# Forgetting attention: the gate projection's blocks issued in two halves, their eviction moved within DVE's order

**Trace summary.** The page is one execution under the profiler, slowest core; times in us unless marked ns, Lnnn a source line. Parts: engine busy times, 40 slices in busy tenths (PEclk is TensorE's granted clock), DMA queues, the critical chain, the costliest instruction groups (busy, mean ns, idle before and its releaser), DMA issues.

```text
span 1373.1 us, 30059 instructions
## 1 busy us (share of the span) xinstructions
PE 1327.1 (97%) x12384; PEld 1265.6 (92%) x12384; DVE 995.9 (73%) x1636; ACT 774.8 (56%) x1353; POOL 116.3 (8%) x151
## 2 busy tenths in 40 slices
PE   7999999999999999999997999999999998999998
PEld 7998979889989999989995999999999788999986
DVE  5769998969876665584998768776575655887754
ACT  5596775559555444464669654444455555644443
POOL 3000000000002110000103002221000100122100
PEclk9999998999999999999999999999999999999999
DMA  7734611223636555545663355555565611555561
GB/s 237 212 117 155 185 64 34 76 83 104 204 124 191 183 189 190 181 146 155 200 214 94 107 184 164 185 183 190 174 180 182 187 62 62 184 184 183 172 211 62
DMA packets 197810, 212.70 MB, mean 155 GB/s; under 512 B 8972, under 2 KB 186924, under 8 KB 197564
## 3 DMA queue, kind: packets, MB, share of 16 engines
q1 hardware_dynamic: 195132, 201.46, 45.7%
q0 software_dynamic: 2464, 9.52, 2.4%
q10 hardware_dynamic: 96, 0.02, 0.0%
HBM read 209.33 MB, written 1.65 MB: 154 GB/s over the span
## 4 chain that ended last, share of the span: by engine, by line
PE 89%; DVE 6%; ACT 3%; issue 1%; DMA 0%; SPq 0%; DVEq 0%; ACTq 0%
PE pb L473 21%; PE pb L474 21%; PE pb L475 21%; PE pb L2428 2%; PE pb L2752 1%; PE pb L2753 1%; PE pb L2754 1%; PE pb L2264 1%; PE pb L2253 1%; PE pb L2372 1%; PE pb L2373 1%; PE pb L2374 1%; DVE pj L1690 1%; ACT pj L1299 1%; DVE w_lo L517 1%
## 5 line engine op out<-in xcount | busy, mean ns | idle before, releaser
L517 DVE TENSOR_TENSOR w_lo<-raw,w_hi 128x1024 fp32r<-128x1024 f32 (+2 forms) x384 | 468.7, 1224 | 134.5 <-ACT w_hi L511 133.5
L511 ACT ACTIVATE w_hi<-raw 128x1024 fp32r<-128x1024 f32 (+2 forms) x384 | 396.5, 1041 | 280.3 <-PE pb L475 219.3
L473 PE MATMUL pb<-x_hi,w_hi 128*128 128x256 f32 x1848 | 526.0, 285 | 3.0 <-DVE w_lo L517 2.8
L474 PE MATMUL pb<-x_lo,w_hi 128*128 128x256 f32 x1848 | 523.2, 283 | 0.0
L475 PE MATMUL pb<-x_hi,w_lo 128*128 128x256 f32 x1848 | 523.1, 283 | 0.0
L473 PEld LDWEIGHTS pb<-x_hi,w_hi 128*128 128x128 f32 x1848 | 355.0, 192 | 6.0 <-DVE w_lo L517 3.9
L474 PEld LDWEIGHTS pb<-x_lo,w_hi 128*128 128x128 f32 x1848 | 354.9, 192 | 0.2
L475 PEld LDWEIGHTS pb<-x_hi,w_lo 128*128 128x128 f32 x1848 | 354.9, 192 | 0.0
L766 POOL TENSOR_TENSOR sub<-sub,rstd 128x256 f32<-128x256 f32 x66 | 71.8, 1102 | 574.1 <-ACT sub L1159 574.1
L473 PE MATMUL pb<-act_hi,w_hi 128*128 128x256 f32 x392 | 110.9, 283 | 0.0
L475 PE MATMUL pb<-act_hi,w_lo 128*128 128x256 f32 x392 | 110.9, 283 | 0.0
(11 more groups left out here) (369 smaller groups left out, 2290.2 us busy)
## 6 DMA issues: line engine op xcount, KB each, us to landing
raw<-in_ffn_w_up_dram SPq DMA_DIRECT2D x55, 1024.0 KB, 5.1
raw<-in_w_in_dram SPq DMA_DIRECT2D x28, 1024.0 KB, 5.2
raw<-in_ssd_w_in_dram SPq DMA_DIRECT2D x20, 1024.0 KB, 5.3
raw<-in_ffn_w_down_dram SPq DMA_DIRECT2D x16, 1024.0 KB, 5.1
raw<-in_fox_w_in_dram SPq DMA_DIRECT2D x16, 1024.0 KB, 5.7
raw<-in_ffn_w_down_dram SPq DMA_DIRECT2D x16, 896.0 KB, 5.0
raw<-in_ffn_w_gate_dram SPq DMA_DIRECT2D x11, 1024.0 KB, 5.3
raw<-in_ssd_w_out_dram SPq DMA_DIRECT2D x8, 1024.0 KB, 5.5
```

What stands on the lines that cost most here:

```text
L473: pe.matmul(o, w_hi[m][:, k, :], hi[:, k0 + k, :], start=first and k == 0, stop=False)
L474: pe.matmul(o, w_hi[m][:, k, :], lo[:, k0 + k, :], start=False, stop=False)
L511: act.activation(piece(ly, u, w_hi[m], nk, m), raw_piece(ly, u, s, nk, m), ACT.Copy).then_inc(sem("w_hi_ready"), 1)
L517: dve.tensor_tensor(piece(ly, u, w_lo[m], nk, m), raw_piece(ly, u, s, nk, m), piece(ly, u, w_hi[m], nk, m).bitcast(F32), ALU.subtract).the ...
```

**Timings so far.**

- median of 3 runs: 1375.15 us (1375.1 to 1375.48)
- profiled execution: 1374.88 us
- its span: 1373.1 us
- mean granted TensorE clock: 0.983
- TensorE busy: 1327.1 us (97%)
- DVE busy: 995.9 us (73%)
- ScalarE busy: 774.8 us (56%)
- chain that ended last: PE 89%, DVE 6%, ACT 3%, issue 1%

**Computes.**

```python
def fox_attention(h, w_in, b_f, q_norm_g, k_norm_g, w_out):
    proj = h @ w_in
    q = rmsnorm(proj[..., :FOX_D].reshape(bsz, s_len, FOX_HEADS, FOX_HEAD_DIM), q_norm_g)
    k = rmsnorm(proj[..., FOX_D:2 * FOX_D].reshape(bsz, s_len, FOX_HEADS, FOX_HEAD_DIM), k_norm_g)
    v = proj[..., 2 * FOX_D:3 * FOX_D].reshape(bsz, s_len, FOX_HEADS, FOX_HEAD_DIM)
    gate = proj[..., 3 * FOX_D:4 * FOX_D]
...
    for i in range(s_len // Q_BLOCK):
        qs, qe = i * Q_BLOCK, (i + 1) * Q_BLOCK
        sc = jnp.einsum('bhqd,bhkd->bhqk', q[:, :, qs:qe], k[:, :, :qe]).astype(jnp.float32) * scale
        sc = sc + cum[:, :, qs:qe, None] - cum[:, :, None, :qe]
        mask = (qs + jnp.arange(Q_BLOCK))[:, None] >= jnp.arange(qe)[None, :]
        p = jax.nn.softmax(jnp.where(mask, sc, -jnp.inf), axis=-1)
        outs.append(jnp.einsum('bhqk,bhkd->bhqd', p.astype(v.dtype), v[:, :, :qe]))
...
    return (o * jax.nn.sigmoid(gate)) @ w_out
```

**Patch.** In the even steps only the second half (k = 4 to 7) of a gate block is computed; its first half (k = 0 to 3) comes one step sooner, in the odd step before it, between the transposes and the value product. Block 0 keeps both halves in step 0. DVE evicts a block in the block's own even step, after that unit's maximum, and no longer in the odd step between mask and maximum. The instructions and their sizes stay the same.

```diff
--- before.py
+++ after.py
@@ -2168,13 +2168,13 @@
                         dve.wait_ge(sem("turned"), i - NS + 1)
                     tt(sc[s][:, :, 0:n], pb[i % 2][:, 0:2 * n].rearrange("p (h k) -> p h k", k=n),
                        key_bias[qc][:, heads[0]:heads[1] + 1:2, 0:n], ALU.add).then_inc(sem("masked"), 1)
-                if i % 2 and i < FOX_UNITS:
+                if i < FOX_UNITS:
+                    dve.wait_ge(sem("masked"), i + 1)
+                    dve.tensor_reduce(fox_stat[:, 0, x:x + 3:2], sc[s][:, :, 0:n], AX_X, ALU.max, negate=True).then_inc(sem("max_ready"), 1)
+                if i % 2 == 0 and i < FOX_UNITS:
                     j = i // 2
                     dve.wait_ge(sem("block_done"), L["fox_g"].item0 + j + 1 + BANKS)
                     tt(gate_t[:, j, :], pb[5][:, 0:T], rstd[:, :], ALU.mult).then_inc(sem("evac_done"), 1)
-                if i < FOX_UNITS:
-                    dve.wait_ge(sem("masked"), i + 1)
-                    dve.tensor_reduce(fox_stat[:, 0, x:x + 3:2], sc[s][:, :, 0:n], AX_X, ALU.max, negate=True).then_inc(sem("max_ready"), 1)
                 if i % 2 and i < FOX_UNITS:
                     fox_rest(i // 2 + LOOKAHEAD)
                 if i >= 7 and (i - 7) % O_GROUP == 0:
@@ -2671,6 +2671,20 @@
             pe.wait_ge(sem("evac_done"), L["fox_v"].evac0 + BANKS + M_PER_UNIT)
             pe.wait_ge(sem("qk_ready"), 2)
             gates = L["fox_g"]
+
+            def gate_tiles(j, first, last):
+
+                if first == 0:
+                    pe.wait_ge(sem("w_lo_ready"), gates.item0 + j + 1)
+                    pe.wait_ge(sem("evac_done"), gates.evac0 + BANKS + j)
+                w = j % M_PER_UNIT
+                for k in range(first, last):
+                    mm(pb[5][:, 0:T], w_hi[w][:, k, :], x_hi[:, k, :], start=k == 0, stop=False)
+                    mm(pb[5][:, 0:T], w_hi[w][:, k, :], x_lo[:, k, :], start=False, stop=False)
+                    ins = mm(pb[5][:, 0:T], w_lo[w][:, k, :], x_hi[:, k, :], start=False, stop=k == KC - 1)
+                if last == KC:
+                    ins.then_inc(sem("block_done"), 1)
+
             for i in range(FOX_UNITS + 3):
                 if i < FOX_UNITS:
 
@@ -2684,16 +2698,10 @@
                     ins.then_inc(sem("score_done"), 1)
                 if i == 0:
                     pe.wait_ge(sem("evac_done"), L["fox_v"].evac1 + BANKS)
+                if i == 0:
+                    gate_tiles(0, 0, KC // 2)
                 if i % 2 == 0 and i < FOX_UNITS:
-                    j = i // 2
-                    pe.wait_ge(sem("w_lo_ready"), gates.item0 + j + 1)
-                    pe.wait_ge(sem("evac_done"), gates.evac0 + BANKS + j)
-                    w = j % M_PER_UNIT
-                    for k in range(KC):
-                        mm(pb[5][:, 0:T], w_hi[w][:, k, :], x_hi[:, k, :], start=k == 0, stop=False)
-                        mm(pb[5][:, 0:T], w_hi[w][:, k, :], x_lo[:, k, :], start=False, stop=False)
-                        ins = mm(pb[5][:, 0:T], w_lo[w][:, k, :], x_hi[:, k, :], start=False, stop=k == KC - 1)
-                    ins.then_inc(sem("block_done"), 1)
+                    gate_tiles(i // 2, KC // 2, KC)
                 if 2 <= i < FOX_UNITS + 2:
                     j = i - 2
                     nb, s = j // O_GROUP % 2 + 1, j % NS
@@ -2704,6 +2712,8 @@
                         for b in range(nb):
                             ins = turn(pb[2 + j % 2][:, P * (nb * h + b):P * (nb * h + b) + P], sc[s][:, h, P * b:P * b + P])
                     ins.then_inc(sem("turned"), 1)
+                if i % 2 and i + 1 < FOX_UNITS:
+                    gate_tiles((i + 1) // 2, 0, KC // 2)
                 if i >= 3:
                     j = i - 3
                     q, r = divmod(j, O_GROUP)
```

**After the run.** New time over old: 0.9957, so close to no change.

| | before | after |
|---|---|---|
| median of 12 runs, same comparison | 1375.32 us (1368.38 to 1376.79) | 1367.72 us (1365.23 to 1373.14) |
| ratio after / before | | 0.9957 (95%: 0.9945 to 0.9969) |
| profiled span | 1373.1 us | 1367.6 us |
| mean granted clock | 0.983 | 0.988 |

The kernel is faster by 0.43%, which on 1375 us is 5.9 us. The page of the changed kernel; the third line is the granted clock in tenths over 40 slices.

A forecast was written before the change was run, and what follows sets the result against it. TensorE was taken to bound the stretch, losing time mainly in clock. The terms 3.4 + 0.9 + 0.5 = 4.8 us were kept as 4.5, since the tail's fall can move: 1370.6 us, range 1368.6 to 1374.5.

The forecast's parts named there:

- the one fall that was named: Mid-loop clock fall, about 1125.8 to 1132.6 us, TensorE at half rate for 6.8 us: expected to go.
- its largest term: Attention loop: no thin stretch left between gate blocks 1 to 7, so the first clock fall goes, 3.4 us.
- The tail keeps its fall: Loop's tail behind the last block: work unchanged, second fall near 1146.2 us stays, though it can begin in another place.
- The waits: TensorE in the loop: block 1's eviction wait goes, 0.9 us; short waits for ScalarE's copy covered, 0.5 us; longest, 1.4 us, stays.
- the eviction's move costs nothing: DVE in the loop: its eviction moves to a moment at which it would wait for scores anyway, at no cost.
- The way to the other side: Halves thin even steps: a fall stays in the loop, the tail's begins some 3.4 us earlier; about 1376 us.

**Why the direction was right and several of the steps were not.**

The prediction said: faster by 4.5 us, to 1370.6 us, with a range from 1368.6 to 1374.5. Measured were 1367.72 us beside a kernel before at 1375.32 us; the ratio 0.9957 (0.9945 to 0.9969) makes 5.9 us, and on the 1375.15 us from which the prediction started 1369.2 us. The direction and the one fall that was named came true. That the sum came near is in part luck: its largest term was too large, and a part of the gain as large came from what the sum put at nothing.

**The main cause: TensorE spends less time at half its clock.** In the profiles, 13.7 us of half rate within the attention loop and its tail went to none, and the stage from the first score to the up projection from 91.6 us to 84.8 us. Over the runs, lost clock (span x (1 - mean granted clock), of the whole execution) fell from 20.9 us to 14.9 us. A least-squares line through all 152 runs of the nine kernels of this study, with one slope for all and a level for each kernel, gives 0.58 us of time for each us of lost clock. By that line, an estimate, the 6.0 us are worth 3.5 us of the 5.6 us by which the means differ (against 60 runs of the kernel before; against the 12 of the first comparison it was 6.5 us), and 2.1 us remain at equal clock.

**The clock part has two sources, and the prediction saw one.** It held that the fall in the middle comes from the thin stretch of transposes and narrow products between two whole gate blocks, and that halves remove it. The runs bear this out: of the profiles of kernels with whole blocks four of five showed this fall, of those with halves none of four. That is one profile for each kernel, and the one with whole blocks, the eviction moved and 14 added matmuls had no fall there. But the prediction gave the step 3.4 us, the price of the one fall that the profile before showed, and this term was too large. Between whole and halved blocks, with the same eviction, lay 1.9 us, 1.9 us and 1.6 us, with 0, 7 and 14 matmuls added ahead of the first block; the mean is 1.8 us (+- 1.0), of which the line gives some 1.4 us to the clock. The fall lasted 6.8 us in one profile, 3.4 us in three and was missing in one; a profile shows one draw.

**The other source shows when matmuls are added, and its cause stays open.** With 14 matmuls (1.7 us of work) added ahead of the first block, the kernel before was not slower: 0.9991 of before (0.9978 to 1.0005), its lost clock 15.9 us where it had been 20.9. The whole change brings 5.6 us (+- 1.2) on the mean of the runs without added matmuls, and 1.2 us (+- 1.7) with the same 14 in both kernels. Moving the eviction alone brought 3.8 us (+- 1.5) without them and nothing (-0.4 +- 1.8) with them: its lost clock went up from 17.5 to 19.5 us while that of the kernel before went down. So by the same line some 2 us of the 5.6 us come from the eviction's move by way of the clock, and are gone with 14 more matmuls. The change was measured where the kernel before stood badly. Whether that is the place of the loop in time, or how far TensorE runs behind DVE and ScalarE, isn't shown: the added matmuls change both. Against the place in time alone speaks that in the same code ahead of the loop some falls lie at other places from profile to profile. And the size of the clock's share is uncertain, as the record of the clock can miss a part of a fall at the start of an execution; the times don't depend on that record.

**"The tail keeps its fall" wasn't borne out.** The prediction took the tail behind the last block as unchanged, its fall as given, and so its share of the gain as nothing. The changed kernel's profile had no fall there (granted clock 1.00 from 1140 to 1148 us), and with 14 added matmuls it had one of 3.4 us. With whole blocks two of five profiles had one, with halves one of four, so that the change can't be said to remove it. In the two profiles of before and after it counted: of the 6.8 us by which the stage is shorter, 4.1 us lie between the first score and the last block's end (53.6 us, now 49.5), 1.8 us between there and the output projection's first matmul (11.6 us, 1139.4 to 1151.0; now 9.8 us, 1136.5 to 1146.3), and 0.9 us between that and the up projection (26.4 us, now 25.5), as the output projection began at half rate before. The profile's 6.8 us and the mean of the runs are different questions: the first counts two falls that this execution had.

**The waits went nearly as predicted.** The 0.9 us that block 1 waited for its eviction are gone. Of the three waits for ScalarE's copy, 2.5 us, two were left with 2.1 us: a gain of 0.4 us where 0.5 was expected. The prediction thought that both short ones would be covered and that only the longest lay behind the last block. One short wait (0.5 us) in the middle of the loop went; the other lies behind the last block as well, and grew from 0.5 to 0.87 us, while the longest shrank from 1.45 to 1.24. At equal clock, by the line through all runs, moving the eviction is worth 1.7 us (+- 0.7), with 14 added matmuls too, and the halves 0.4 us (+- 0.6) more. Of the 1.7 us the profile shows 0.9 as a wait; the rest isn't explained.

**That the eviction's move costs nothing was right, but it is more than a bystander: the halves need it.** With the halves alone, and the eviction left in the odd step, the kernel took 1373.61 us, 1.0002 of before, and that with the best clock of all (lost clock 13.8 us); at equal clock it was 4.7 us slower than the kernel before. The first half wants bank 5 in the odd step, in which DVE empties it only behind that unit's mask: TensorE waited for it seven times, 4.7 us in all. The two parts don't add up from what each brings alone: 0.25% for the eviction, none for the halves, 0.43% together.

**The way to the other side**, which the prediction gave as its strongest, was that halves thin the even steps out, so that a fall stays in the loop and the tail's begins earlier. No profile with halves shows a fall in the loop. The tail's fall in the changed kernel with 14 added matmuls (from 1143.4 us, 5.8 us behind the last block's end; in the kernel before 6.8 us behind it) did not add to one in the loop.

In every profile here the recorded clock is at 1.00 or at 0.50; values between them are means of a window in which it changed. The Trainium skill, "TensorE: Matmul & The Clock Gate", section "What's actually happening", names these two states. The same page, section "HAM oscillation — how this bites in real kernels", ties the throttle to gaps in which TensorE idles. Here the measurement differs: in the 4 us ahead of the fall at 1125.8 us TensorE idled once, for 0.5 us, and was busy with transposes and narrow products. A longer idle stretch in the tail, 1.24 us, brought no fall in the changed kernel; with 14 added matmuls a fall began 0.6 us behind the same one.

**What to carry to other kernels.**

A loop that mixes thin TensorE work (transposes, 64-column products) with dense work is better off with the dense work in smaller portions at every step: worth 1.8 us (+- 1.0) of 1370 here, most of it by the clock. Before an accumulation into a bank is begun a step sooner, its eviction has to be moved a step sooner too, or the wait (4.7 us here) eats the gain. The falls that one profile shows are a draw: add a microsecond or two of harmless work to both kernels and compare them at each position before a difference of 0.3% is credited to the change.

**What was not expected of the hardware.**

- 14 added dense matmuls (1.7 us of work) left the kernel before at 0.9991 of its time, with 5 us less of lost clock over the runs. In its profile the falls in the loop's middle and tail were of 3.4 us each and not of 6.8; which property of the added work does it isn't shown.
- Falls also move in code that is the same: ahead of the loop, the profile before has them at 221, 249, 276 and 593 us, where the one after has them at 273, 303 and 399 us. The Trainium skill, "TensorE: Matmul & The Clock Gate", section "What's actually happening", says that the monitor's window runs freely and doesn't start anew with a kernel. The two profiles are in line with it.
- A busy TensorE isn't safe from a fall: it came behind a stretch in which the engine was busy for all but 0.5 us of 4, with 64-column products and transposes.
